# The rotary turn of two attention layers moved from TensorE matmuls to transfers within SBUF

### Which function is being tuned?

```python
u = einsum("bsd,de->bse", rmsnorm(x, mix_norm_g), w_in)          # 1024 -> 2816
a_b, a_c, a_x, q, k, v, c_in = split(u)
y_a = a_b * causal_depthwise_conv(a_c * a_x, short_conv_w)        # 3 taps
x1, x2 = split(q, 2, axis=-1)                                     # rotary, also for k; halves of 32
q = concatenate([x1 * cos - x2 * sin, x2 * cos + x1 * sin])
a = softmax(q1 k1 / 8) - lam * softmax(q2 k2 / 8)                 # causal, 4 heads of two maps each
y_b = rmsnorm(a @ v, diff_subln_g) * (1 - lam_init)
y_c = silu(layernorm(causal_depthwise_conv(glu(c_in), conf_dw_w)))  # 31 taps
x = x + concatenate([y_a, y_b, y_c]) @ w_out
x = x + swiglu(rmsnorm(x, ffn_norm_g))                            # hidden 2816
```

### What does the change do?

The matrix and its 16 matmuls go. For each of the eight q and k tiles of a layer the transfer queue waits for the copy in ybuf and issues four transfers of 32 partitions, which put the halves, swapped, into a new tile, turned; the sign is in the sine table. The weight loads of that stage stand in the same queue between the turns. The heads start at slot 22, so the last step of head 3 lies behind the chunks. The ratio of the row sums becomes a tensor_scalar with its factors as per-partition scalars, and the scaled squares of the row sums move to ScalarE. GpSimd makes each low part in four instructions and no longer in two.

```diff
-HEAD_SLOT = 21
+HEAD_SLOT = 22
...
-        rows2 = small[:, 112:120]
+        rows2 = small[:, 136:152]
...
+        turned = big("turned", 42, [P, 2, S])
...
+            def turn_halves(l, i):
+
+                sp.wait_ge(R["rope_in"], 8 * l + i + 1)
+                if i >= 2:
+                    sp.wait_ge(rot_read, 7 + 8 * l + i - 1)
+                for h in (0, 64):
+                    for a, b in ((h, h + 32), (h + 32, h)):
+                        sp.dma_start(turned[a:a + 32, i % 2, :], ybuf[b:b + 32, i % 2, :]).then_inc(turn_landed[i % 2], 16)
+
+            done = 8
+            for l in range(LAYERS):
+                T = T_BLOCK1 + l * T_LAYER
+                loads(done, T + 14)
+                for i in range(8):
+                    turn_halves(l, i)
+                    load(T + 14 + i, T + 14 + i)
+                done = T + 22
+            loads(done, T_ALL)
...
-                half = CB * P // 2
-                for h in range(2):
+                part = CB * P // 4
+                for h in range(4):
...
-                    mm(ROT[:, :], rot2, ybuf[:, i % 2, :], start=True, stop=True).then_inc(rot_ready, 1)
...
-                    pe.wait_ge(rot_read, (RO + min(2 * h + 5, 8)).value())
...
-                    if half == 0 and 9 <= n < 17:
-                        rotate_l(n - 9)
...
+                    if i == NT - 1:
+                        act.wait_ge(R["exp_ready"], (SS + (8 * h + 8)).value())
+                        act.activation(eps_rows, rows2[:, r0:r0 + 2 * NT:2], ACT.Square, scale=float(np.sqrt(P * EPS)))
...
-                        if s == 40:
+                        if s == 41:
...
-                            act.wait_ge(rot_ready, Count(6 + i).loop(l, 8).value())
+                            act.wait_ge(turn_landed[i % 2], Count(64 * (i // 2)).loop(l, 256).value())
...
-                    dve.wait_ge(rot_ready, Count(8 + i).loop(l, 8).value())
+                    dve.wait_ge(turn_landed[i % 2], Count(64 * (i // 2 + 1)).loop(l, 256).value())
                     if i % 2:
-                        tt(tmp2[:, 0:S], ROT[:, :], sinr, ALU.mult).then_inc(rot_read, 1)
+                        tt(tmp2[:, 0:S], turned[:, i % 2, :], sinr, ALU.mult).then_inc(rot_read, 1)
                     else:
-                        mul3(tmp2[:, 0:S], ROT[:, :], 0.125, sinr).then_inc(rot_read, 1)
+                        mul3(tmp2[:, 0:S], turned[:, i % 2, :], 0.125, sinr).then_inc(rot_read, 1)
...
-                    mul3(ratio, rows2[:, 2 * i:2 * i + 1], neglam, rinv2[:, 2 * i + 1:2 * i + 2])
-                    if i == NT - 1:
-                        mul3(eps_rows, rows2[:, 0:2 * NT:2], P * EPS, rows2[:, 0:2 * NT:2])
+                    ts(ratio, rinv2[:, 2 * i + 1:2 * i + 2], row[0], neglam, ALU.mult, ALU.mult)
...
+                y_rest("head3", lo_[:, 1, :])
...
-    consts[:, C["inv2"]] = inv2[p % 32]
+    consts[:, C["inv2"]] = np.where(p < 32, -inv2[p % 32], inv2[p % 32])
```

More of the change, by code:

```diff
@@ L68 @@
 _at = 0
-for _name, _n in (("ident", P), ("rot1", P), ("rot2", P), ("ones", P), ("halves", 2), ("inv1", 1), ("inv2", 1),
+for _name, _n in (("ident", P), ("rot1", P), ("ones", P), ("halves", 2), ("inv1", 1), ("inv2", 1),
                   ("rcount", 64)):
@@ L201, in build @@
         rot1 = cst[:, C["rot1"]:C["rot1"] + P]
-        rot2 = cst[:, C["rot2"]:C["rot2"] + P]
         ones = cst[:, C["ones"]:C["ones"] + P]
@@ L318, in build @@
         shift_landed = sem("shift_landed")
+        turn_landed = [sem(f"turn_landed{i}") for i in range(2)]
         hi_ready = sem("hi_ready")
@@ L401, in _ @@
                             .then_inc(shift_landed, 16)
[L402 to L413, removed]
@@ L415, in _, with loads @@
-            for t in range(8 + 4 * trips, T_ALL + 2):
-                load(t, t if t < T_ALL else t - T_ALL)
+            def loads(start, end):
+                trips = (end - start) // 4
+                with sp.Fori(0, trips) as r:
+                    for c in range(4):
+                        slot, odd = (start + c) % 4, (start + c) % 2
+                        t = Count(start + c).loop(r, 4)
+                        chunk, landed, split = t.value(), t.half().value(16), (t + -3).value()
+                        for v in (landed, split, chunk * (P * CB * P) * 4):
+                            sp.compute_val(v)
+                        src = weights[bass.ds(chunk, 1), :, :].rearrange("o p c -> (o p) c")
+                        sp.wait_ge(raw_landed[odd], landed)
+                        sp.wait_ge(lo_ready, split)
+                        sp.dma_start(raw[:, slot * CB * P:(slot + 1) * CB * P], src).then_inc(raw_landed[odd], 16)
+                for t in range(start + 4 * trips, end):
+                    load(t, t)
@@ L418, in _ @@
+            loads(done, T_ALL)
+            for t in range(T_ALL, T_ALL + 2):
+                load(t, t - T_ALL)
             for m in range(KD):
@@ L429, in rest @@
                 pool.wait_ge(hi_ready, (t + 1).value())
-                half = CB * P // 2
-                for h in range(2):
-                    two = cols((v % 2) * (CB * P) + h * half, half)
+                part = CB * P // 4
+                for h in range(4):
+                    two = cols((v % 2) * (CB * P) + h * part, part)
                     x_ = pool.tensor_tensor(wl[:, :, :].rearrange("p s n -> p (s n)")[:, two],
-                                            raw[:, cols((v % 4) * (CB * P) + h * half, half)],
+                                            raw[:, cols((v % 4) * (CB * P) + h * part, part)],
                                             wh[:, :, :].rearrange("p s n -> p (s n)")[:, two].bitcast(F32),
@@ L873, in lam_sum @@
                     mm(TR[:, 0:2], ones, lamp, start=True, stop=True).then_inc(R["lam_psum"], 1)
-                RO = Count(7).loop(l, 8)
                 SS = Count(4 * NU).loop(l, 32)
@@ L1240, in exps @@
                 def exps(h, i):
-                    n = (i + 1) * P
+                    n, r0 = (i + 1) * P, 2 * NT * (h % 2)
                     for m in range(2):
@@ L1245, in exps @@
                         act.activation(lp[:, i % 2, m, 0:n], SC[m][:, 0:n], ACT.Exp, bias=negmx2[:, u:u + 1],
-                                       accum_out=rows2[:, u:u + 1]).then_inc(R["exp_ready"], 1)
+                                       accum_out=rows2[:, r0 + u:r0 + u + 1]).then_inc(R["exp_ready"], 1)
+                    if i == NT - 1:
+                        act.wait_ge(R["exp_ready"], (SS + (8 * h + 8)).value())
+                        act.activation(eps_rows, rows2[:, r0:r0 + 2 * NT:2], ACT.Square, scale=float(np.sqrt(P * EPS)))
                 def put(h, i):
@@ L1829, in combine @@
                     ratio = rinv2[:, 2 * i:2 * i + 1]
-                    dve.reciprocal(rinv2[:, 2 * i + 1:2 * i + 2], rows2[:, 2 * i + 1:2 * i + 2])
+                    row = [rows2[:, 2 * (NT * (h % 2) + i) + m:2 * (NT * (h % 2) + i) + m + 1] for m in range(2)]
+                    dve.reciprocal(rinv2[:, 2 * i + 1:2 * i + 2], row[1])
                     dve.drain()
-                    mul3(ratio, rows2[:, 2 * i:2 * i + 1], neglam, rinv2[:, 2 * i + 1:2 * i + 2])
-                    if i == NT - 1:
-                        mul3(eps_rows, rows2[:, 0:2 * NT:2], P * EPS, rows2[:, 0:2 * NT:2])
+                    ts(ratio, rinv2[:, 2 * i + 1:2 * i + 2], row[0], neglam, ALU.mult, ALU.mult)
                     dve.drain()
@@ L2054 @@
     consts[:, C["ident"]:C["ident"] + P] = np.eye(P)
-    for name, dim, half in (("rot1", 16, 8), ("rot2", 64, 32)):
-        for h in (0, 64):
-            for i in range(half):
-                consts[h + half + i, C[name] + h + i] = -1.0
-                consts[h + i, C[name] + h + half + i] = 1.0
+    for h in (0, 64):
+        for i in range(8):
+            consts[h + 8 + i, C["rot1"] + h + i] = -1.0
+            consts[h + i, C["rot1"] + h + 8 + i] = 1.0
     consts[:, C["ones"]:C["ones"] + P] = 1.0
```

### What did one profiled run look like?

One profiled execution on the slowest core, in us unless ns is written; L12 is line 12 of the kernel. 1 busy time (PEld: TensorE's weight loads), 2 busy tenths in 40 slices (PEclk: granted clock), 3 DMA queues, 4 the chain that ended last, 5 costly groups with the idle time before them and its releaser, 6 DMA issues.

```text
span 1947.6 us, 28239 instructions
## 1 busy us (share of the span) xinstructions
PE 1906.0 (98%) x8686; PEld 1510.4 (78%) x8686; DVE 930.6 (48%) x1324; ACT 738.3 (38%) x1164; POOL 950.2 (49%) x692
## 2 busy tenths in 40 slices
PE   7999999999999999999999999999999999999996
PEld 6766668888888888767788888887767788888885
DVE  7667644456666222876533333222776443333123
ACT  5245553333332232566433232222566432323222
POOL 3322224445656554754455555454754445555453
PEclk9999999999999999999999999999999999999998
DMA  7111112223222333211222222232211222222322
GB/s 247 65 55 44 44 55 97 87 87 108 92 101 90 105 100 101 81 55 55 87 87 97 97 97 97 98 107 99 87 55 44 86 96 99 91 98 94 106 97 86
DMA packets 48956, 173.94 MB, mean 89 GB/s; under 512 B 5488, under 2 KB 6512, under 8 KB 48624
## 3 DMA queue, kind: packets, MB, share of 16 engines
q1 hardware_dynamic: 48880, 172.96, 26.6%
HBM read 169.82 MB, written 2.10 MB: 88 GB/s over the span
## 4 chain that ended last, share of the span: by engine, by line
PE 88%; DVE 4%; POOLq 2%; issue 2%; ACT 1%; DVEq 1%; POOL 1%; DMA 0%; ACTq 0%; SPq 0%
PE bank L510 22%; PE bank L490 22%; PE bank L491 22%; PE bank L547 3%; PE bank L548 3%; PE bank L554 3%; POOLq L451 2%; PE bank L524 1%; PE bank L748 1%; PE bank L530 1%; PE bank L525 1%; PE bank L777 1%; PE bank L791 1%; PE bank L919 1%; PE bank L902 1%
## 5 line engine op out<-in xcount | busy, mean ns | idle before, releaser
L433 POOL TENSOR_TENSOR wl<-raw,wh (+1 forms) x626 | 869.5, 1410 | 905.4 <-ACT wh L986 905.1
L986 ACT ACTIVATE wh<-raw 128x1024 fp32r (+1 forms) x313 | 331.7, 1060 | 826.3 <-PE bank L510 681.1
L490 PE MATMUL bank<-xh,wh 128*128 128x512 f32 x1336 | 530.4, 397 | 0.7 <-ACT wh L986 0.7
L491 PE MATMUL bank<-xl,wh 128*128 128x512 f32 x1336 | 521.5, 390 | 0.0
L510 PE MATMUL bank<-xh,wl 128*128 128x512 f32 x1336 | 340.0, 393 | 0.0
L490 PEld LDWEIGHTS bank<-xh,wh 128*128 128x128 f32 x1336 | 251.6, 188 | 59.3 <-issue 7.4
L491 PEld LDWEIGHTS bank<-xl,wh 128*128 128x128 f32 x1336 | 251.7, 188 | 56.0 <-issue 4.3
L510 PEld LDWEIGHTS bank<-xh,wl 128*128 128x128 f32 x1336 | 248.5, 188 | 57.9 <-issue 6.7
L490 PE MATMUL bank<-hh,wh 128*128 128x512 f32 x528 | 208.0, 394 | 0.0
L491 PE MATMUL bank<-hl,wh 128*128 128x512 f32 x528 | 208.0, 394 | 0.0
L1390 DVE TENSOR_TENSOR ybuf<-bank,rstd 128x512 f32<-128x512 f32 x95 | 65.3, 688 | 224.7 <-PE bank L510 222.7
(11 more groups left out here) (292 smaller groups left out, 2306.5 us busy)
## 6 DMA issues: line engine op xcount, KB each, us to landing
raw<-in_weights SPq DMA_DIRECT2D x313, 512.0 KB, 3.3
xs<-in_x SPq DMA_DIRECT2D x4, 512.0 KB, 7.0
out_t<-xs SPq DMA_DIRECT2D x8, 256.0 KB, 2.1
w1k<-in_w SPq DMA_DIRECT2D x1, 1024.0 KB, 9.2
w1v<-in_w SPq DMA_DIRECT2D x1, 1024.0 KB, 10.4
shifted<-kvraw SPq DMA_DIRECT2D x8, 124.0 KB, 2.4
posi<-in_positions SPq DMA_DIRECT2D x2, 256.0 KB, 8.2
cst<-in_consts SPq DMA_DIRECT2D x1, 290.0 KB, 4.8
```

The costliest lines, as they stand in the source:

```text
L433: x_ = pool.tensor_tensor(wl[:, :, :].rearrange("p s n -> p (s n)")[:, two], raw[:, cols((v % 4) * (CB * P) + h * half, half)], wh[:, :, : ...
L490: mm(b[:, :], w, kh(k), start=first and k == 0, stop=False)
L491: mm(b[:, :], w, kl(k), start=False, stop=False)
L986: return act.activation(o, i, ACT.Copy, scale=scale)
```

### What were the times without the change?

| | |
|---|---|
| time, median of three runs | 1947.74 us |
| profiled execution | 1949.4 us, span 1947.6 us |
| mean granted clock of TensorE | 0.993 |
| TensorE matmuls busy | 1906.0 us (98%) |
| VectorE busy | 930.6 us (48%) |
| ScalarE busy | 738.3 us (38%) |
| GpSimd busy | 950.2 us (49%) |

### What was expected?

TensorE, busy 98% of the span, was taken to bound the kernel. From 1947.7 us, less 14.4 us for the matmuls and 8.8 us for the copy wait, plus 4 us coming back, gave 1928.5 us; predicted 1929 us, range 1919 to 1942.

### What happened to the run time?

The kernel needs nearly the same time, 0.25% less.

The kernel after takes 1942.35 us (median of eight runs, 1940.21 to 1943.94) beside 1947.11 us for the kernel before, a ratio of 0.9975 with a 95% interval of 0.9966 to 0.9984: faster by 4.8 us, where 1929 us was forecast. The profiled execution has a span of 1941.5 us.

The account below looks back on a forecast made before the run.

Parts of the forecast that it names:

- Off TensorE's path: Projection stage: the turn's transfers cost TensorE nothing, as one lands in 2.4 us and half a chunk or more is available.
- 8.8 us from the wait for the copy: Turn in each layer: 2.9 us wait for ScalarE's copy into ybuf plus some 1.5 us slow matmuls vanish; 2 x 4.4 us.
- 14.4 us from the 16 matmuls: Projection stages: removing 16 turns by matmul from TensorE saves about 0.9 us each after overlap, 14.4 us.
- the 8.8 us less 4 us: TensorE's waits: 8.8 us won at the copy into ybuf, 4 us given back for low parts and head 3.
- 1 us a layer for a late low part: Around the former stall: GpSimd is busy with tap additions and a low part, so TensorE waits 1 us per layer.
- 1 us for the tail of head 3: Layer's end: head 3 is normalised half a chunk later, before the layer norm's second spread in the same bank; 1 us per layer.
- Quarters: GpSimd's low parts in four instructions: they only shorten what VectorE's ratio instruction meets; no time counted.
- The way to a slower kernel: Shared in-order queue: turns behind loads waiting for GpSimd cost TensorE 2 us at each of 16 turns, 1957 us; slower 0.07.

### Why was the prediction wrong?

**The main cause.** The kernel did get faster, by 4.8 us, but not by the 18 us forecast. The change took the 16 matmuls off TensorE, but the turn that replaced them is 3.85 us long from the end of the copy to VectorE's first use, because four transfers of 32 partitions are issued in a row on one queue (1.8 us from first to last issue, then 2.0 us to land). This time lies in a round that the engines' fixed orders close: copy on ScalarE, turn, VectorE's product and sum, then its row maximum, the exponential on ScalarE, and only then ScalarE's next copy. That round took 10.5 us at the first head, and VectorE waited for 14 of the 16 turns, 19.8 us. With the turn as one transfer of 128 partitions, which leaves the halves in place, the kernel took 1929.56 us instead of 1942.35 us, and VectorE waited for 4 turns; with two of 64 partitions it took 1930.93 us; with four of 32 partitions, equally in place, 1944.17 us. So 11 to 13 us hang on the row of issues beside the kernel after, 13 to 15 us beside the four in place.

**Off TensorE's path, because a comparable transfer lands in 2.4 us and half a chunk or more lies between copy and use.** This is the step that failed. Half a chunk, 2.7 us, was there: the copy of tile 1 ended at 812.19 us, and TensorE reached the first score at 815.29 us, 3.1 us later. But the way from the copy to that score is not one landing. The 2.4 us were those of a single transfer of 124 KB; each 64 KB transfer of the turn did land in 2.0 us, but the issues before the last were left out, which makes the turn 3.85 us, and so were VectorE's product and sum behind it, which were done only at 817.92 us, 5.7 us after the copy. Of one transfer's fixed time the Trainium skill (DMA: Bandwidth & Descriptors, Anatomy of one DMA) says about 2.0 us, on the path issued by GpSimd. On SP's queue the trace shows about as much from issue to landing, the moving of the data included: a median of 2.0 us for 64 KB and, in the kernel with one transfer, 2.3 us for 256 KB.

**8.8 us from the wait for the copy, since nothing on TensorE needs it at that point.** Wrong: the first score needs the same copy one slot later, through lk, the turned keys. The 2.9 us wait before turned into 2.7 us, and 1.5 and 1.1 us followed in the next chunk. TensorE's waits in the two projection stages went from 10.4 us in all to 15.0 us (sums of the rows of waits), and the granted clock over 31 us at the first head fell from 0.94 to 0.83, with matmuls 0.43 us apart behind the longest wait as they were before. The clock did not make the loss: with four transfers in place it stayed at 0.94 there, and the stage took 131.1 us all the same. Moving ScalarE's copy ahead of the tap products, with the four transfers kept, brought the kernel to 1934.64 us, so with the long turn the lateness of the copy costs as well. With one transfer the same move gave 1926.65 us, 2.9 us less than without it and not clear of the noise, so the two gains do not add up.

**14.4 us from the 16 matmuls.** The size fits, and the agreement of the kernel with one transfer, 1929.56 us, with the 1929 us forecast is in part luck. There the two stages took 249.5 us instead of 266.0 us, 16.5 us less, and TensorE's busy time in them fell by 16.6 us, from 255.3 us to 238.7 us; 14.4 us were forecast for the turns, and part of the rest is the granted clock, 1.00 in the second layer's stage beside 0.99 before. TensorE's waits in them were 10.7 us beside 10.4 us before, so the 8.8 us less 4 us that the forecast took from waits did not come even with the short turn.

**1 us a layer for a late low part, 1 us for the tail of head 3.** Neither came. No row of TensorE's waits in the layers of the kernel after names a low part, and at the tail 0.4 us a layer stand for head 3's product where 0.9 us stood for the layer norm's reciprocal before.

**Quarters, the low parts in four instructions, only shorten what VectorE meets.** Right in direction, but counted as nothing: with two instructions put back the kernel took 1945.44 us, 3 us more, though the intervals overlap. VectorE's product of two SBUF tiles in the feed-forward took 1105 ns beside quarters and 1592 ns beside halves. The Trainium skill (SBUF — State Buffer, Who interferes with whom) says that a VectorE instruction with two SBUF inputs contends with a GpSimd instruction that reads SBUF, over a shared read interface. The trace agrees in that shorter GpSimd instructions gave shorter VectorE ones, though GpSimd's own four take 2.83 us where two took 2.55 us.

**The way to a slower kernel, a turn behind a load in the one queue.** In the kernel after it cost little: the turn of tile 0 was issued 0.5 us after its copy, behind a weight load, and all others of the first layer 0.02 to 0.03 us after theirs. It did happen once the copy came early: the turn of tile 2 was issued 2.9 us after its copy, behind a weight load. That the time would be slower did not come true.

What stays open: a turn that swaps the halves with fewer than four issues on one queue was not tried; the runs with one and two transfers leave the halves in place. Nor were the other parts of the change run by themselves: the heads one slot later, the ratio as a tensor_scalar, and the squares on ScalarE.

### What carries over to other kernels?

A transfer that replaces a matmul is to be costed as all its issues in a row plus the landing, counted from the end of what feeds it; where several engines with fixed orders close a round through it, compare the round with the bound engine's work per round, not the transfer with an idle gap. Once the round is the shorter of the two, a shorter transfer wins nothing more: here two issues were as good as one within the noise, and four cost 11 to 13 us. And when an instruction is removed because an engine waits at it, look for the next instruction that needs the same data: here the wait moved from the turn to the first score almost whole.

### What did the hardware show beyond that?

A transfer within SBUF kept its queue 0.5 to 0.6 us per issue, and no less for fewer partitions (medians of 584 ns for 32, 524 ns for 64 and 471 ns for all 128), while the weight loads of 512 KB showed 0.33 us. Whether the halves were swapped did not matter: four transfers with the halves swapped and four in place both gave VectorE 3.12 us of waiting at the turn of tile 1.
